# Two-block transformer on one core: which engine makes the low halves of the weights in the second block's up projections and seams

### Which function is being tuned?

```python
def second_block(x, p, norm_g, ffn_wi, ffn_wo, ...):
    h = x
    for i in range(DEPTH):                                   # DEPTH = 2
        g = norm_g[i]
        h = h + 0.5 * rms_norm_2(swiglu(rms_norm_2(h, g[0]), ffn_wi[i, 0], ffn_wo[i, 0]), g[1])
        hn = rms_norm_2(h, g[2])
        ...                                                  # y = dilated or window attention of hn, with its own wqkv and wo
        h = h + rms_norm_2(y, g[3])
        h = h + 0.5 * rms_norm_2(swiglu(rms_norm_2(h, g[4]), ffn_wi[i, 1], ffn_wo[i, 1]), g[5])
        e = p[i] @ ple_proj[i]
        gate = jax.nn.sigmoid(rms_norm_2(h, g[6]) @ ple_gate[i])
        h = h + rms_norm_2(e * gate, g[7])
    return h
```

### What does the change do?

In the up projections of the second block `lo_by_pool` now answers no, so DVE makes all four low halves of a unit, and POOL none. In every seam DVE makes both low halves that fall there: that of slot 2 at the start of chunk 4, now ahead of the `half_row` of that chunk, and that of slot 3 at the start of chunk 6. POOL's subtraction in the seam is gone.

```diff
         def lo_by_pool(st, n0):
-            if st.kind in ("wo2", "gates") or st.kind == "down" and not st.conv or st.part is not None and st.kind in ("br", "in") and (st.kind, st.part) != ("br", 1):
+            if st.kind in ("wo2", "gates") or st.kind in ("up", "down") and not st.conv or st.part is not None and st.kind in ("br", "in") and (st.kind, st.part) != ("br", 1):
                 return False
             return n0 % SPLIT == SPLIT - 1
...
                 if st.kind == "norm2":
                     for c in range(KD):
+                        if c in (4, 6):
+                            n = STAGES[STAGES.index(st) + 1].n + LEAD + (c - 6) // 2
+                            lo_part(dve, n, n, None, None)
                         if st in seams:
                             post = STAGES[STAGES.index(st) - 1]
                             if c == 0:
...
                             dve.tensor_copy(ssq[:, 0, 3:4], mhalf[:, 0:1]).then_inc(gtb_free, 1)
-                        if c == KD // 2:
-                            n = STAGES[STAGES.index(st) + 1].n + LEAD - 1
-                            lo_part(dve, n, n, None, None)
                         dve.wait_ge(hhi_done, st.nt + c + 1)
...
                     pool.tensor_tensor(rs[:, t, w0:w0 + w], ms[:, t, w0:w0 + w], mhalf[:, 0:w], ALU.pow).then_inc(rs_ready, 1)
-                if st.kind == "norm2":
-                    n = STAGES[STAGES.index(st) + 1].n + LEAD
-                    lo_part(pool, n, n, None, None)
```

### What does the profiler show before the change?

How to read it: one execution, slowest core, us unless ns; L and a number is a source line. 1 busy time by engine, 2 the same in 40 slices (tenths; PEclk the granted TensorE clock), 3 DMA queues, 4 the chain that set the end, 5 groups by cost and what they waited for, 6 DMA issues and landing times. The chain is left out here.

```text
span 2630.4 us, 46361 instructions
## 1 busy us (share of the span) xinstructions
PE 2502.9 (95%) x17358; PEld 2210.2 (84%) x17358; DVE 1617.4 (61%) x2415; ACT 1325.9 (50%) x2127; POOL 585.1 (22%) x429
## 2 busy tenths in 40 slices
PE   6999999999899998899999999997999999989998
PEld 5876899888599988875899899886998799758986
DVE  3655777566467756764777465545665654556545
ACT  3444565443546645445476455444544554445544
POOL 1110333221022321110233233020231232112311
PEclk9999999999999999999999999998999999989999
DMA  8565555555245655465556566562465466524663
GB/s 280 179 223 198 164 168 183 180 163 184 89 129 169 192 164 161 137 207 173 166 170 191 170 210 197 170 201 87 129 187 195 151 191 197 165 84 139 189 201 120
DMA packets 332946, 450.55 MB, mean 171 GB/s; under 512 B 28192, under 2 KB 207392, under 8 KB 332768
## 3 DMA queue, kind: packets, MB, share of 16 engines
q1 hardware_dynamic: 332400, 446.58, 53.9%
q0 software_dynamic: 368, 1.57, 0.2%
HBM read 446.99 MB, written 1.05 MB: 170 GB/s over the span
## 5 line engine op out<-in xcount | busy, mean ns | idle before, releaser
L740 DVE TENSOR_TENSOR wlo<-raw,whi 128x1024 fp32r<-128x1024 f32 (+4 forms) x631 | 806.3, 1290 | 660.1 <-ACT whi L734 655.5
L734 ACT CAST whi<-raw 128x1024 fp32r<-128x1024 f32 (+2 forms) x776 | 768.5, 1007 | 670.6 <-PE S L1037 236.8
L1053 PE MATMUL S<-hhi,whi 128*128 128x256 f32 x1952 | 546.9, 280 | 3.4 <-DVE wlo L740 1.8
L1053 PE MATMUL S<-hlo,whi 128*128 128x256 f32 x1952 | 544.7, 280 | 1.2 <-DVE hlo L1930 1.1
L1053 PE MATMUL S<-hhi,wlo 128*128 128x256 f32 x1952 | 544.6, 279 | 0.0
L740 POOL TENSOR_TENSOR wlo<-raw,whi 128x1024 fp32r<-128x1024 f32 (+3 forms) x145 | 338.4, 2334 | 712.2 <-ACT whi L734 711.3
L1053 PEld LDWEIGHTS S<-hhi,whi 128*128 128x128 f32 x1952 | 366.5, 188 | 5.2 <-issue 3.6
L1053 PEld LDWEIGHTS S<-hlo,whi 128*128 128x128 f32 x1952 | 366.3, 188 | 1.8 <-DVE hlo L1930 1.7
L1053 PEld LDWEIGHTS S<-hhi,wlo 128*128 128x128 f32 x1952 | 366.4, 188 | 0.0
L1053 PE MATMUL G<-hhi,whi 128*128 128x256 f32 x1088 | 305.6, 281 | 1.1 <-DVE wlo L740 0.7
L1053 PE MATMUL G<-hlo,whi 128*128 128x256 f32 x1088 | 302.4, 280 | 0.1
(11 more groups left out here) (368 smaller groups left out, 4456.2 us busy)
## 6 DMA issues: line engine op xcount, KB each, us to landing
raw<-in_ffn_wi SPq DMA_DIRECT2D x352, 256.0 KB, 3.6
raw<-in_w_up SPq DMA_DIRECT2D x264, 256.0 KB, 3.4
modw<-in_w_mod SPq DMA_DIRECT2D x192, 256.0 KB, 4.7
raw<-in_w_in SPq DMA_DIRECT2D x192, 256.0 KB, 3.0
raw<-in_ffn_wo SPq DMA_DIRECT2D x160, 256.0 KB, 3.6
raw<-in_w_down SPq DMA_DIRECT2D x120, 256.0 KB, 3.3
raw<-in_a_wqkv SPq DMA_DIRECT2D x72, 256.0 KB, 3.0
raw<-in_w_o SPq DMA_DIRECT2D x48, 256.0 KB, 3.4
```

The source lines that it names most:

```text
L734: act.copy(whi[:, n0 % SPLIT, z, w], raw[:, n0 % RAW, z, w]).then_inc(hi_done, 1)
L740: eng.tensor_tensor(wlo[:, n0 % SPLIT, z, w], raw[:, n0 % RAW, z, w], whi[:, n0 % SPLIT, z, w].bitcast(F32), ALU.subtract)\
L1053: mm = pe.matmul(out_[:, m * T:(m + 1) * T], w, x, start=first and c == 0 and m == 0 and z == 0, stop=last and c == kc - 1 and z == len(te ...
```

### How long did it take before?

| | |
|---|---|
| time, median of 3 (lowest to highest) | 2631.74 us (2623.59 to 2633.38) |
| the profiled execution: its time, its span | 2632.22 us, 2630.4 us |
| granted PE clock, mean | 0.982 |
| PE busy | 2502.9 us, 95% |
| PEld busy | 2210.2 us, 84% |
| DVE busy | 1617.4 us, 61% |
| ACT busy | 1325.9 us, 50% |
| POOL busy | 585.1 us, 22% |
| `wlo` by DVE, line 740 | 631 instructions, 806.3 us, mean 1290 ns |
| `wlo` by POOL, line 740 | 145 instructions, 338.4 us, mean 2334 ns |

### Faster or slower?

About level: a run takes 0.43% less time than it did.

The changed kernel takes 2621.32 us (median of 12 runs, 2615.73 to 2627.30), the kernel before 2632.18 us (12 runs beside them). The ratio is 0.9957, 95% interval 0.9948 to 0.9967: by the ratio 11.3 us faster, between 8.7 and 13.7 (the two medians differ by 10.9). The predicted 2628 us was on the right side and the time lies in the range, 1.3 us above its lower end; the gain is more than twice the 4.3 us of the sum.

A forecast was written before the change was run, and what follows sets the result against it. The prediction took PE to bound the kernel where the change acts, with only the seams able to move. It took 4.3 us of PE's waits off 2631.7 us, giving about 2628 us, between 2620 and 2635.

The forecast's parts named there:

- the 4.3 us of the sum: Second block, seams into the qkv and gate products: PE's four waits for a DVE low half vanish, 4.3 us off 2631.7.
- the body of the up projections: Up projections: PE busy all 11.30 us of a unit, low halves three slots ahead, so the edit is worth nothing either way.
- DVE is not busier in a unit: Up projections: DVE may not get busier despite one more 1.22 us subtraction, as POOL's subtraction stretches a DVE instruction meeting it.
- all of DVE's work in the seam: Seam: DVE's work ends earlier though it does more; chunks 4 and 5 by 1703.5 us, against 1705.2 in the old order.
- which low half PE waits for: Seam: slot 2's low half came behind the stretched addition, 1703.20 to 1704.42 us; going first, it runs about 1700.67 to 1701.9.
- The strongest case against: Eight seams: second subtraction ahead of chunk 6 holds up PE 1.22 us each, 9.8 us, giving 2641.5; over 0.5% slower: 0.02.

### Why was the prediction right in sign and range, and short in size?

**The main cause.** The kernel became faster because in the seams of the second block (the stage `norm2` between two products) POOL no longer subtracts 128x1024 numbers (2.4 us) at the moment when DVE has an operation on two operands in SBUF. That operation, the last addition to the residual, took 2.49 us beside POOL and takes 0.74 alone. The seams' part of the change alone gained 8.4 us (5.0 to 11.8) of the 11.3 (8.7 to 13.7). With POOL's subtraction merely begun 3.35 us later in the seam, all else as before, the kernel gained 7.6 us (4.5 to 10.8); with a subtraction of POOL that nobody waits for put back beside DVE in the changed kernel, 5.8 of the 11.3 us were lost again. In these seams, which engine makes the low half is not what counts. The Trainium skill, SBUF — State Buffer, section "SBUF: two separate sides", says that VectorE and GpSimd share a pair of ports as an exclusive lock, held for a whole instruction, and that a VectorE instruction with two SBUF inputs is subject to it against a GpSimd instruction that reads SBUF. By that rule, the trace agrees: the addition, begun 0.45 us into POOL's subtraction, ended 0.55 us behind its end (2062.34 against 2061.79 us), and low halves with one operand in PSUM ran beside POOL in 0.88 us, unstretched.

**Right: the body of the up projections is worth next to nothing.** The prediction said that PE is busy for all of an 11.30 us unit and that low halves are three slots ahead. With that part of the change alone DVE's subtractions there went from up to 2.77 us, beside POOL, to at most 1.23, and PE's bodies did not shift, but for 0.33 us in the first that all the other profiles have as well; the runs show 2.6 us (0.3 to 5.0), of which the trace places 0.9 us, at PE's wait before the last projection, which varies from kernel to kernel (below). Also right: DVE is not busier in a unit, 6.80 us with four subtractions against 7.56 with three, because it is held up no more.

**Right: all of DVE's work in the seam ends earlier although it is more.** In the seam before the first qkv product the low halves of chunks 4 and 5 were forecast to be through at 1703.5 us and those of 6 and 7 at 1705.6; they were at 1703.75 and 1705.66, with the whole stretch 0.28 us later.

**Wrong: which low half PE waits for.** The prediction let PE wait for the low half of slot 2 (a slot is 128x1024 numbers of the weights), which DVE made in the seam behind its stretched addition, and let it gain by going first. Going first alone, with POOL's subtraction left where it was, made no difference (ratio 0.9997, interval 0.9984 to 1.0009). The four listed waits, one in each of the two qkv and the two gate products, are at the first slot of the product's second unit (the second 512 columns), about 11 us after POOL's subtraction began, at the end of a chain through DVE's chunks 4 and 5, ACT's chunks 6 and 7, the sums of squares, POOL's power, ACT's cast and DVE's subtraction. It hurts only before the qkv and gate products, where ACT waits for the norm's factor ahead of its next cast: in the two seams between an attention and an up projection the addition was stretched by the same 1.75 us, and PE's place changed by 0.05 us. With the first slot of the second unit split earlier instead, ahead of the sums of squares, PE's waits for DVE's low halves were gone although the addition still took 2.49 us; the time stayed (ratio 0.9998, 0.9987 to 1.0010), as other waits took their place. The sum had the right list of waits, and the right four products, by luck: the change removed POOL's subtraction too, and with it the stretch to which all four waits were due.

**Wrong: the size of the term.** The sum took 4.3 us, the total of PE's listed waits for DVE's low halves, off the 2631.7 us of before (which gives 2627.4 us, where the forecast says 2628). The time stayed within the forecast range by the range's width, as the gain was 2.6 times that term. What PE loses at such a wait is more than the list says: in the first gate product 1.23 us in the list was a distance of 1.62 us from one matmul to the next, where 0.23 is usual, and the next one came 0.11 us late as well, 1.50 us in all. At slot 2 PE lost another 0.26 us, 0.38 and 0.34 instead of 0.23 us between matmuls, which the list does not hold at all. Over these four products the two profiles differ by 7.12 us (0.85, 1.78, 1.81 and 2.68), of which 0.85 us is the gap before the last projection (1.80 to 0.95 us); that gap went from 0.54 to 2.38 us among the other kernels, with no order that follows the edits, so it is no sure part of the gain. The 6.3 us without it is what the term measured, against 4.3.

**Not foreseen: the clock of PE behind the first gate product.** The granted clock in the seam that follows it, first before, then after:

```profile
2087.00:2097.00 10.00, 7.87 (x52) 7.19 (x50) 6.97 (x16) 4.28 (x9) 2.20 (x3) 0.83 0.17 54
```

```profile
2083.60:2093.20 9.60, 7.20 (x59) 6.51 (x57) 7.39 (x17) 4.17 (x9) 1.07 (x2) 1.00 0.19 56
```

Before, the clock lay at the lower of its two levels (1.2 GHz) in a part of it, while PE was busy:

```profile
2091.20:2094.40 3.20, 3.19 (x14) 2.83 (x14) 1.25 (x4) 1.44 (x4) 0.00 (x0) 0.50 0.00 0
```

It is worth 1.07 us. The clock was 1.00 there in the four profiles in which slot 3's low half had been taken from POOL or put later, also in the one with a subtraction of POOL put back beside DVE, and 0.82 to 0.86 in the other four. Ahead of it PE had passed the same pause of 2.39 us from one matmul to the next in seven of the eight profiles, with the fall and without it (4.22 us in the eighth, that with slot 4 split earlier), so that pause alone does not decide; what made the clock fall is not settled. In the other direction, the first seam of the block lost 1.49 us at a granted clock of 0.76 or 0.77 in the profile of after and in three more, with POOL's part in the seams or without it, and none in the rest. And the first attention, which no edit touches, gained 1.01 us at 0.87 instead of 0.79. No cause is shown for these two; they follow no one edit.

**What stays open.** The four products' 6.3 us and the clock's 1.07 us behind the first gate product make 7.3 of the 11.3 us (8.7 to 13.7). The same two terms are 7.2 to 7.3 us in the profiles of the kernels with the seams' part alone and with POOL's subtraction begun later, whose runs gained 8.4 and 7.6 us. What is left, about 4 us by the middle of the interval and 1.4 by its lower end, no trace ties to the change: the up projections' part gained 2.6 us (0.3 to 5.0) in its runs and next to nothing in its profile.

**The strongest case against** was that the second subtraction, which DVE took over from POOL ahead of chunk 6, holds PE up by 1.22 us in each seam. PE did not wait there: in the seams with the stretched addition chunk 6 was ready earlier than before, as the 1.75 us that DVE got back were more than the 1.21 us it took over.

### What carries over to other kernels?

Before giving GpSimd a share of VectorE's work, look at what VectorE does at that moment: in these traces an operation on two operands in SBUF was held up for the rest of GpSimd's instruction, while one with an operand in PSUM was not. Where the two meet on a chain that sets when the next buffers are ready, moving the GpSimd instruction by a few microseconds can be worth as much as taking it away. And a wait of PE names only the last step: follow it back through every engine to the first late instruction, and take its price from the distance between matmuls, not from the list of waits.

### What did the runs show of the hardware?

A subtraction of 128x1024 numbers on POOL took 1.90 us where it worked in place on one float32 tensor and 2.4 us (2.38 to 2.44) in the seams, where it read two tensors and wrote a third. In the second block an instruction of DVE on two operands in SBUF that began while POOL subtracted weights ended 0.5 to 1.1 us behind the end of POOL's: the additions of 2.49 us 0.55 us behind it, the subtractions of 2.53 and 3.03 us 1.07 and 1.08 us, those in the up projections before (most of them 2.57 to 2.60 us long) 1.08 or 1.09 us. In these cases POOL had begun first, and its own time was not lengthened. Where it began while a subtraction of DVE still ran, it was: before, 2.58 us beginning 0.33 us ahead of the end of DVE's, and 2.69 us beginning 0.42 us ahead, both in the third up projection. Which of the two engines began first decided which one was held up.
